# Order of gelu, gate product and next block in the feed-forward up stage of a hybrid encoder step

## The chip, the cores and the metric

One launch on one Trainium2 chip, the same program on all 8 cores. The metric is the device time of the slowest core in microseconds (us), as the median of several runs. Each core has five engines with an instruction stream each: TensorE (PE, matmuls), VectorE (DVE), ScalarE (ACT), GpSimd (POOL) and SyncE (SP, which issues DMAs). They wait for each other through semaphores only.

## The reference, cut to what matters

The kernel computes one encoder layer: a mixer (state space, pooling and memory attention branches, gated and merged), a residual, and then a feed-forward part with a causal depthwise convolution of width 3:

```python
def conv_ffn(h, buf, w_ffn_up, w_dw, b_dw, w_ffn_down):
    L = h.shape[1]
    up = h @ w_ffn_up
    a, g = jnp.split(up, 2, axis=-1)
    ext = jnp.concatenate([buf.astype(a.dtype), a], axis=1)
    conv = ext[:, 0:L] * w_dw[0]
    for k in range(1, CONV_W):
        conv = conv + ext[:, k:k + L] * w_dw[k]
    conv = conv + b_dw
    act = jax.nn.gelu(conv) * g
    return act @ w_ffn_down, ext[:, -(CONV_W - 1):]
...
    h2 = rmsnorm(x, p['g_pre2'])
    f, conv_new = conv_ffn(h2, conv_buf, p['w_ffn_up'], p['w_dw'], p['b_dw'], p['w_ffn_down'])
    x = x + rmsnorm(f, p['g_post2'])
```

The model width is 1024 and the feed-forward width `D_FF` is 2816, that is 22 blocks of 128 channels. There are two prompts of 8192 tokens and 16 sample streams of 16 tokens.

## The kernel before, in words

Each core has a quarter of one prompt. A first part of the program (to about 500 us) rebuilds the state that the core's own stretch starts from; then the core's own tokens run in four tiles: tiles 0, 1 and 3 of 520 columns each, and tile 2 of 496 prompt columns and two sample streams of 16, 528 in all. Channels lie on partitions, tokens along the free dimension, so one block is 128 x 520.

For each tile, `back` does the gates, branches, output projection and residual, and `ffn` the feed-forward. `ffn` has an up stage of 22 blocks (`NFF`), named by `jq` here and in the text, and a down stage of 8 output groups, between which the scan and attention work of the next tile is put.

In the up stage each block goes through these steps:

- PE (`ffn`, by `group`, L538) makes two groups of 16 matmuls: `("a", j, jq)`, the convolution's input, and `("gt", j, jq)`, the factor g. Each result lies in one of four PSUM slots of two banks, taken in turn (`slot_op`). With four slots and two groups a block, the group `gt` of block jq+2 takes the slot that `gt` of block jq had, and `a` of jq+2 that of `a` of jq. Before it opens a slot, PE waits until all readers of the former tenant are done.
- ACT (`ffn`) waits for `a`, copies the two history columns into the work buffer `ab` (L1280), copies `a` from PSUM behind them (L1287; in tile 0 a small piece of 8 columns is scaled by L1285 first), writes the third tap with the bias into `cb` (L1292), and keeps the last two columns as history (L1297). In tile 2 each of these is three instructions, for the prompt's two halves and for the samples. "The copies" means these four steps together. When they are done the `a` slot is free.
- DVE (`ffn`) waits for the freed `a` slot and adds the other two taps in place: L1893 and L1896, each a product with a per-channel scalar and an addition over 520 columns.
- ACT (`gelu`, L1260, and L1263 for the samples in tile 2) waits for the second tap (`s_c2`), and for the reader of the `tb` buffer of three blocks before, and writes gelu to `tb`.
- DVE (`gate`, L1885) waits for `gt` and gelu (`s_gl`) and multiplies both into `actT`, which frees the `gt` slot.

`ab` and `cb` are double (by `jq % 2`), `tb` is triple. The order on each engine is the order in which the code is written. In the kernel before, ACT does the copies of block jq and then gelu of block jq-1; DVE does both taps of jq and then the gate product of jq-1. After the loop both do gelu and gate product of block 21.

In tiles 0 to 2, PE also puts two matmul groups for the next tile's pooling (`pool_mm`) behind the block 0; they take two slots as well, which makes `gt` of block 1 take the slot of `gt` of block 0. DVE scales them (`yp_out`, L1676) after the taps of block 0. After block 21 PE does `chunk_turn` (L730, two slots of 16 transposes; the first takes the slot of `a` of block 20, the second the one of `gt` of block 20), and then the first down group, `dn` 0 (44 matmuls, L538), whose k-steps read `actT` in the order of the blocks. Tile 3 has neither, and `dn` 0 follows the last `gt`. ACT reads each `dn` group by L1324.

Of the kernel before, what the change touches and what calls it, by code (L numbers as in the profile page):

```python
# [130 lines left out]
def build(M):  # L131
# [260 lines left out]
    def full_wait(eng, key):  # L392
        ap, s, k, fr = full_at[key]
        eng.wait_ge(s, k)
        return ap, fr

    def freed(eng, key):
        s, k = free_at[key]
        eng.wait_ge(s, k)
# [599 lines left out]
    def edge_pieces(t):  # L999
        if t["j"]:  # L1000
            return a_pieces(t)
        return [("half", 0, 8, HC), ("half", 8, t["hn"], HC + 8), ("half", t["hn"], t["n"], HC + t["hn"])]
# [13 lines left out]
    def act_prog(ac):  # L1016
# [3 lines left out]
        def halves(buf, t):  # L1020
            return buf[:, 0:t["n"]].rearrange("p (a b) -> p a b", a=2)
# [230 lines left out]
        def gelu(t, jq):  # L1252
            j, n = t["j"], t["n"]
            u = NFF * j + jq
            ac.wait_ge(s_c2, u + 1)
            if u >= 3:
                freed(ac, ("gt",) + divmod(u - 3, NFF))
            n0 = t["segs"][0]["n"]
            o = u % 3
            ins = ac.activation(out=tb[:, o, 0:n0], in_=cbuf[jq % 2][:, HC:HC + n0], func=AF.Gelu)  # L1260
            if len(t["segs"]) > 1:
                ao = t["segs"][1]["ao"]
                ins = ac.activation(out=tb[:, o, n0:n].rearrange("p (a b) -> p a b", a=2),  # L1263
                                    in_=cbuf[jq % 2][:, ao:ao + 36].rearrange("p (a b) -> p a b", a=2)[:, :, 0:16], func=AF.Gelu)
            ins.then_inc(s_gl, 1)

        def ffn(t):
            j, n, hn = t["j"], t["n"], t["hn"]
            for jq in range(NFF):
                u = NFF * j + jq  # L1270
                ap, fr = full_wait(ac, ("a", j, jq))
                if jq == 0:
                    full_wait(ac, ("ys", j, 1))
                if u == 0:
                    ac.wait_ge(s_const["ch"], 16)
                if u >= 2:
                    ac.wait_ge(s_c2, u - 1)
                ab = abuf[jq % 2]
                for sg in t["segs"]:
                    ins = ac.copy(out=ab[:, sg["ao"] - HC:sg["ao"]], in_=ahist[:, jq, sg["sid"], :])  # L1280
                ins.then_inc(s_ahi, 1)
                for i, pc in enumerate(edge_pieces(t)):
                    src, dst = a_views(t, pc, ap, ab)
                    if j == 0 and i == 0:
                        ac.activation(out=dst, in_=src, func=AF.Identity, scale=hflag).then_inc(fr, 1)  # L1285
                    else:
                        ac.copy(out=dst, in_=src).then_inc(fr, 1)  # L1287
                if u >= 2:
                    ac.wait_ge(s_gl, u - 1)
                for i, pc in enumerate(a_pieces(t)):  # L1290
                    src, dst = a_views(t, pc, ap, cbuf[jq % 2])
                    ac.activation(out=dst, in_=src, func=AF.Identity, scale=prm[:, P_WDW + jq * 3 + 2:P_WDW + jq * 3 + 3],  # L1292
                                  bias=prm[:, P_BDW + jq:P_BDW + jq + 1]).then_inc(fr, 1)
                ac.wait_ge(s_ahi, u + 1)
                for sg in t["segs"]:
                    hf, c = divmod(sg["c0"] + sg["n"] - HC, hn)
                    ac.copy(out=ahist[:, jq, sg["sid"], :], in_=ap[:, hf, c:c + HC]).then_inc(fr, 1)  # L1297
                if jq:
                    gelu(t, jq - 1)
            gelu(t, NFF - 1)  # L1300
            ac.preload_act_table_set(LNEXP)
            nt = mains[j + 1] if j + 1 < NM else None
            for ot in range(8):
                if nt is not None:
                    if ot == 0:
                        ac.wait_ge(s_gl, NFF * (j + 1))
                        zc_out(nt, 0)
                        zc_out(nt, 1)
                    elif ot == 1:
                        u_out(nt)  # L1310
                    elif ot == 2:
                        probs(nt, 0)
                    elif ot == 3:
                        q_out(nt)
                        inv_den(nt, 0)
                    elif ot == 4:
                        probs(nt, 1)
                    elif ot < 7:
                        inv_den(nt, ot - 4)
                        probs(nt, ot - 3)  # L1320
                    else:
                        inv_den(nt, 3)
                ap, fr = full_wait(ac, ("dn", j, ot))
                ac.copy(out=halves(m2T[:, ot, :], t), in_=ap[:, :, 0:hn]).then_inc(fr, 1)  # L1324
                freed(ac, ("dn", j, ot))
                square(m2T[:, ot, 0:n], n)
# [49 lines left out]
        for t in mains:  # L1376
            back(t)
            ffn(t)
# [5 lines left out]
    def dve_prog(v):  # L1384
# [491 lines left out]
        def ffn(t):  # L1876
            j, n, hn, W = t["j"], t["n"], t["hn"], t["aw"]

            def gate(jq):
                ap, fr = full_wait(v, ("gt", j, jq))  # L1880
                v.wait_ge(s_gl, NFF * j + jq + 1)
                if jq == 0 and j + 1 < NM:
                    full_wait(v, ("pool", j + 1, 1))
                    v.wait_ge(s_phs, sum(len(u["segs"]) for u in mains[:j + 2]))
                v.tensor_tensor(out=halves(actT[:, jq, :], t), in0=ap[:, :, 0:hn], in1=halves(tb[:, (NFF * j + jq) % 3, :], t),  # L1885
                                op=ALU.mult).then_inc(fr, 1)

            for jq in range(NFF):
                u = NFF * j + jq
                ab, cb = abuf[jq % 2], cbuf[jq % 2]  # L1890
                wd = [prm[:, P_WDW + jq * 3 + k:P_WDW + jq * 3 + k + 1] for k in range(3)]
                freed(v, ("a", j, jq))
                m = mark(v.scalar_tensor_tensor(out=cb[:, HC:W], in0=ab[:, HC - 1:W - 1], scalar=wd[1], in1=cb[:, HC:W],  # L1893
                                                op0=ALU.mult, op1=ALU.add))
                v.wait_ge(s_dv, m)
                v.scalar_tensor_tensor(out=cb[:, HC:W], in0=ab[:, HC - 2:W - 2], scalar=wd[0], in1=cb[:, HC:W],  # L1896
                                       op0=ALU.mult, op1=ALU.add).then_inc(s_c2, 1)
                if jq == 0 and j + 1 < NM:
                    yp_out(mains[j + 1])
                if jq:  # L1900
                    gate(jq - 1)
            gate(NFF - 1)
            if j + 1 < NM:
                front_rest(mains[j + 1])
# [498 lines left out]
```

## Time and profile before

| | |
|---|---|
| median of three runs | 1576.63 us (1573.4, 1576.63, 1641.15) |
| the profiled execution, device time | 1569.6 us |
| its span, slowest core (7) | 1567.8 us |
| spans of the eight cores | 1559.4 to 1567.8 us |
| granted TensorE clock, mean of each core | 0.893 to 0.902 |
| busy, core 7: PE, DVE, ACT, POOL | 1228.7, 750.8, 628.4, 359.4 us |

All rows are of core 7, with times in us from the span's start. Lines such as L1893 are lines of the kernel before. A busy time of PE includes the overlap of matmuls that follow each other. The four up stages lie at about 542 to 642, 830 to 927, 1121 to 1229 and 1410 to 1501 us, so they are about a quarter of the span.

### The profile page before, as it was taken

How to read it: one execution, taken by the hardware profiler on the slowest of the kernel's cores; microseconds unless marked ns; L12 is line 12 of the kernel's file. 1: busy time of each engine (PE TensorE's matmuls, PEld its weight loads, DVE VectorE, ACT ScalarE, POOL GpSimd, SP SyncE). 2: the span in 40 equal slices, each digit the busy share in tenths (PEclk: the TensorE clock that was granted, in tenths of full speed). 3: DMA queues.
4: the chain of work that ended last, by engine and by line, in shares of the span. 5: the costliest groups of instructions: out<-in, count | busy, mean ns of one | idle time of the engine just before them, and what ended most of it. 6: DMA issues, size and time to landing. Idle time of an engine off the chain costs nothing.

```text
span 1567.8 us, 29292 instructions; the slowest of 8 cores (1559.4 to 1567.8 us)
## 1 busy us (share of the span) xinstructions
PE 1228.7 (78%) x10368; PEld 950.8 (61%) x10368; DVE 750.8 (48%) x1573; ACT 628.4 (40%) x1332; POOL 359.4 (23%) x425
## 2 busy tenths in 40 slices
PE   2889966639136789989986998799588989959993
PEld 0456733427125467767864786588367766837782
DVE  6766784472102545364355545722734364335522
ACT  3544432313013445533452543245366533354531
POOL 1668430421111400003440000232400003430003
PEclk9999987859667899999997999899799998979997
DMA  9766958279999923335331333253133234222331
GB/s 168 130 108 95 132 108 163 84 85 174 130 123 165 184 90 129 110 116 212 106 132 54 135 102 115 108 200 125 55 108 127 94 108 173 95 81 96 140 120 69
DMA packets 33582, 190.12 MB, mean 121 GB/s; under 512 B 9088, under 2 KB 9984, under 8 KB 19200
## 3 DMA queue, kind: packets, MB, share of 16 engines
q1 hardware_dynamic: 26288, 143.68, 27.3%
q0 software_dynamic: 7152, 44.57, 21.8%
q8 instruction: 86, 1.41, 0.3%
q14 instruction: 56, 0.46, 0.1%
HBM read 223.56 MB, written 39.65 MB: 168 GB/s over the span
## 4 chain that ended last, share of the span: by engine, by line
PE 56%; DVE 14%; issue 10%; ACT 7%; POOL 5%; another core or an unknown queue 4%; DMA 2%; DVEq 0%; ACTq 0%; POOLq 0%; SPq 0%
PE ps L538 43%; ACT s_arena L1292 2%; PE ps L581 2%; DVE s_arena L1893 2%; PE ps L572 2%; DVE s_arena L1885 2%; PE ps L831 2%; DMA s_arena<-wsrc 2%; POOL s_arena L2062 2%; DVE s_arena L1783 2%; PE ps L829 1%; PE ps L552 1%; PE ps L730 1%; ACT s_arena L1287 1%
## 5 line engine op out<-in xcount | busy, mean ns | idle before, releaser
L538 PE MATMUL ps<-s_arena,s_wA 128*128 128x260 bf16 (+1 forms) x6784 | 847.2, 283 | 198.0 <-DMA s_wB<-wbf 71.0
L538 PEld LDWEIGHTS ps<-s_arena,s_wA 128*128 128x128 bf16 x6784 | 666.3, 100 | 353.5 <-issue 235.0
L2062 POOL TENSOR_TENSOR s_arena<-s_arena 128x520 f32<-128x520 f32 (+1 forms) x64 | 103.1, 1642 | 743.1 <-DVE s_arena L1817 743.1
L1825 DVE SCALAR_TENSOR_TENSOR s_arena<-s_arena,ps 128x520 f32<-128x520 f32 (+1 forms) x96 | 66.9, 697 | 270.6 <-PE ps L538 136.1
L1173 ACT ACTIVATE s_arena<-ps,s_hbias 128x520 f32<-128x520 f32 (+1 forms) x96 | 66.8, 698 | 234.8 <-PE ps L538 234.7
L1893 DVE SCALAR_TENSOR_TENSOR s_arena<-s_arena,s_prm 128x520 f32<-128x520 f32 (+1 forms) x88 | 67.2, 764 | 182.2 <-ACT s_ahist L1297 182.2
L1817 DVE SCALAR_TENSOR_TENSOR s_arena<-s_arena,s_prm,s_rstd 128x520 f32<-128x520 f32 (+1 forms) x64 | 81.5, 1321 | 99.3 <-ACT s_rstd L1052 98.8
L1280 ACT COPY s_arena<-s_ahist 128x2 f32<-128x2 f32 x132 | 21.3, 192 | 211.0 <-PE ps L538 208.0
L1029 ACT ACTIVATE s_sq<-s_arena 128x520 bf16<-128x520 f32 (+1 forms) x128 | 78.9, 635 | 46.6 <-DMA s_arena<-xT 19.0
L1292 ACT ACTIVATE s_arena<-ps,s_prm 128x520 f32<-128x520 f32 (+1 forms) x132 | 81.5, 661 | 0.0
L572 PE MATMUL ps<-s_arena,s_wA 128*128 128x512 bf16 x192 | 49.3, 406 | 31.3 <-ACT s_arena L1337 30.8
L1896 DVE SCALAR_TENSOR_TENSOR s_arena<-s_arena,s_prm 128x520 f32<-128x520 f32 (+1 forms) x88 | 67.2, 764 | 9.5 <-DVE s_arena L1893 0.5
L1324 ACT COPY s_arena<-ps 128x520 f32<-128x520 f32 (+1 forms) x32 | 19.0, 595 | 129.5 <-PE ps L538 129.5
L552 PE MATMUL ps<-s_sq,s_onesb 128*128 128x260 bf16 (+1 forms) x256 | 50.7, 293 | 22.9 <-ACT s_sq L1029 21.3
L1885 DVE TENSOR_TENSOR s_arena<-ps,s_arena 128x520 bf16<-128x520 f32 (+1 forms) x88 | 61.1, 695 | 1.2 <-ACT s_arena L1260 0.8
L1260 ACT ACTIVATE s_arena<-s_arena 128x520 bf16<-128x520 f32 (+1 forms) x88 | 58.8, 668 | 5.3 <-DVE s_arena L1896 5.3
L2102 POOL DMA_DIRECT2D wbf<-wsrc x34 | 17.7, 524 | 187.2 <-DVE s_arena L1825 146.0
L2074 POOL TENSOR_TENSOR s_arena<-s_arena 128x520 f32<-128x520 f32 (+1 forms) x32 | 41.3, 1292 | 83.6 <-DVE s_arena L1825 83.5
L581 PE MATMUL ps<-s_arena,s_wA 128*128 128x512 bf16 x192 | 53.0, 378 | 3.8 <-DVE s_arena L1608 3.8
L1287 ACT COPY s_arena<-ps 128x264 f32<-128x264 f32 (+3 forms) x154 | 55.6, 407 | 0.0
L1641 DVE SCALAR_TENSOR_TENSOR s_arena<-s_arena,s_prm,s_rstd 128x520 bf16<-128x520 f32 (+1 forms) x64 | 44.0, 759 | 21.6 <-ACT s_rstd L1052 21.1
L572 PEld LDWEIGHTS ps<-s_arena,s_wA 128*128 128x128 bf16 x192 | 18.6, 101 | 56.8 <-issue 38.9
(229 smaller groups left out, 1545.9 us busy)
## 6 DMA issues: line engine op xcount, KB each, us to landing
s_wA<-wbf SPq DMA_DIRECT2D x84, 1024.0 KB, 5.0
s_wA<-wbf SPq DMA_DIRECT2D x32, 704.0 KB, 4.1
wbf<-wsrc POOLq DMA_DIRECT2D x21, 1024.0 KB, 26.6
s_wA<-xpre POOLq DMA_DIRECT2D x12, 1024.0 KB, 11.7
s_wB<-wbf SPq DMA_DIRECT2D x20, 512.0 KB, 7.0
s_arena<-xT SPq DMA_DIRECT2D x3, 2080.0 KB, 13.2
yT<-s_arena SPq DMA_DIRECT2D x3, 2080.0 KB, 7.0
wbf<-wsrc POOLq DMA_DIRECT2D x8, 704.0 KB, 44.6
```

The costliest lines, as they stand in the source:

```text
L538: ins = pe.matmul(ap[:, hf, 0:hn], lh, rh[:, hf * hn:(hf + 1) * hn], start=kc == 0, stop=kc == kcn - 1)
L572: ins = pe.matmul(ap[:, :], xs[:, kc, q * 128:(q + 1) * 128], wing[:, kc, :], start=kc == 0, stop=kc == 7)
L581: ins = pe.matmul(ap[:, :], xs[:, kc, q * 128:(q + 1) * 128], wing[:, kc, :], start=kc == 0, stop=kc == 7)
L1029: ac.activation(out=sq[:, u % 3, 0:n], in_=src, func=AF.Square, scale=scale).then_inc(s_sq, 1)
L1287: ac.copy(out=dst, in_=src).then_inc(fr, 1)
L1292: ac.activation(out=dst, in_=src, func=AF.Identity, scale=prm[:, P_WDW + jq * 3 + 2:P_WDW + jq * 3 + 3], bias=prm[:, P_BDW + jq:P_BDW + jq ...
L1817: v.scalar_tensor_tensor(out=dst[:, 0:n], in0=m2T[:, ot, 0:n], scalar=prm[:, gofs + ot:gofs + ot + 1], in1=rstd[:, i % 2, 0:n], op0=ALU.mu ...
L1825: v.scalar_tensor_tensor(out=halves(dst, t), in0=halves(tA[:, ot % 4, :], t), scalar=1.0, in1=ap[:, :, 0:hn], op0=ALU.add, op1=ALU.mult).t ...
L1885: v.tensor_tensor(out=halves(actT[:, jq, :], t), in0=ap[:, :, 0:hn], in1=halves(tb[:, (NFF * j + jq) % 3, :], t), op=ALU.mult).then_inc(fr, 1)
L1893: m = mark(v.scalar_tensor_tensor(out=cb[:, HC:W], in0=ab[:, HC - 1:W - 1], scalar=wd[1], in1=cb[:, HC:W], op0=ALU.mult, op1=ALU.add))
L1896: v.scalar_tensor_tensor(out=cb[:, HC:W], in0=ab[:, HC - 2:W - 2], scalar=wd[0], in1=cb[:, HC:W], op0=ALU.mult, op1=ALU.add).then_inc(s_c2, 1)
L2062: po_.tensor_tensor(out=x[:, ot, 0:n], in0=x[:, ot, 0:n], in1=tf[:, u % 3, 0:n], op=ALU.add).then_inc(s_x2, 1)
```

## The change

On ACT, `gelu(t, jq - 1)` is called ahead of the copies of block jq instead of behind them. On DVE, `gate(jq - 1)` is called ahead of the taps of block jq instead of behind them. Every instruction, its operands and its semaphores stay; only the place in the two streams is another. PE, POOL and SP are untouched.

```diff
@@ -1268,6 +1268,8 @@
             j, n, hn = t["j"], t["n"], t["hn"]
             for jq in range(NFF):
                 u = NFF * j + jq
+                if jq:
+                    gelu(t, jq - 1)
                 ap, fr = full_wait(ac, ("a", j, jq))
                 if jq == 0:
                     full_wait(ac, ("ys", j, 1))
@@ -1295,8 +1297,6 @@
                 for sg in t["segs"]:
                     hf, c = divmod(sg["c0"] + sg["n"] - HC, hn)
                     ac.copy(out=ahist[:, jq, sg["sid"], :], in_=ap[:, hf, c:c + HC]).then_inc(fr, 1)
-                if jq:
-                    gelu(t, jq - 1)
             gelu(t, NFF - 1)
             ac.preload_act_table_set(LNEXP)
             nt = mains[j + 1] if j + 1 < NM else None
@@ -1889,6 +1889,8 @@
                 u = NFF * j + jq
                 ab, cb = abuf[jq % 2], cbuf[jq % 2]
                 wd = [prm[:, P_WDW + jq * 3 + k:P_WDW + jq * 3 + k + 1] for k in range(3)]
+                if jq:
+                    gate(jq - 1)
                 freed(v, ("a", j, jq))
                 m = mark(v.scalar_tensor_tensor(out=cb[:, HC:W], in0=ab[:, HC - 1:W - 1], scalar=wd[1], in1=cb[:, HC:W],
                                                 op0=ALU.mult, op1=ALU.add))
@@ -1897,8 +1899,6 @@
                                        op0=ALU.mult, op1=ALU.add).then_inc(s_c2, 1)
                 if jq == 0 and j + 1 < NM:
                     yp_out(mains[j + 1])
-                if jq:
-                    gate(jq - 1)
             gate(NFF - 1)
             if j + 1 < NM:
                 front_rest(mains[j + 1])
```

The first place is ACT at the start of tile 1's up stage, blocks 0 to 2. In the order of before it reads as follows (L1280 to L1297 are the copies of a block, L1260 is gelu):

```order
L1280 COPY s_arena<-s_ahist 128x2
L1287 COPY s_arena<-ps 128x520
L1292 ACTIVATE s_arena<-ps,s_prm 128x520
L1297 COPY s_ahist<-ps 128x2
L1280 COPY s_arena<-s_ahist 128x2
L1287 COPY s_arena<-ps 128x520
L1292 ACTIVATE s_arena<-ps,s_prm 128x520
L1297 COPY s_ahist<-ps 128x2
L1260 ACTIVATE s_arena<-s_arena 128x520
```

In the changed kernel the same place on ACT reads like this, where the copies have lines two higher (L1282, L1289, L1294, L1299):

```order
L1282 COPY s_arena<-s_ahist 128x2
L1289 COPY s_arena<-ps 128x520
L1294 ACTIVATE s_arena<-ps,s_prm 128x520
L1299 COPY s_ahist<-ps 128x2
L1260 ACTIVATE s_arena<-s_arena 128x520
L1282 COPY s_arena<-s_ahist 128x2
L1289 COPY s_arena<-ps 128x520
L1294 ACTIVATE s_arena<-ps,s_prm 128x520
L1299 COPY s_ahist<-ps 128x2
L1260 ACTIVATE s_arena<-s_arena 128x520
```

Gelu of block 0 has moved ahead of the copies of block 1, and so on in each block.

The second place is DVE at the same start of tile 1's up stage. In the order of before it reads as follows (L1893 and L1896 are the two taps, L1676 scales the pooling groups, L1885 is the gate product):

```order
L1893 SCALAR_TENSOR_TENSOR s_arena<-s_arena,s_prm 128x520
L1896 SCALAR_TENSOR_TENSOR s_arena<-s_arena,s_prm 128x520
L1676 TENSOR_SCALAR s_ymp<-ps,s_prm 128x528 x2
L1893 SCALAR_TENSOR_TENSOR s_arena<-s_arena,s_prm 128x520
L1896 SCALAR_TENSOR_TENSOR s_arena<-s_arena,s_prm 128x520
L1885 TENSOR_TENSOR s_arena<-ps,s_arena 128x520
```

In the changed kernel the same place on DVE is this, with the taps at L1895 and L1898:

```order
L1895 SCALAR_TENSOR_TENSOR s_arena<-s_arena,s_prm 128x520
L1898 SCALAR_TENSOR_TENSOR s_arena<-s_arena,s_prm 128x520
L1676 TENSOR_SCALAR s_ymp<-ps,s_prm 128x528 x2
L1885 TENSOR_TENSOR s_arena<-ps,s_arena 128x520
L1895 SCALAR_TENSOR_TENSOR s_arena<-s_arena,s_prm 128x520
L1898 SCALAR_TENSOR_TENSOR s_arena<-s_arena,s_prm 128x520
```

The gate product of block 0, which frees the slot for `gt` of block 1, now stands ahead of the taps of block 1.

The third place is DVE at the end of tile 1's up stage, blocks 20 and 21, where before two gate products stand together:

```order
L1885 TENSOR_TENSOR s_arena<-ps,s_arena 128x520
L1893 SCALAR_TENSOR_TENSOR s_arena<-s_arena,s_prm 128x520
L1896 SCALAR_TENSOR_TENSOR s_arena<-s_arena,s_prm 128x520
L1885 TENSOR_TENSOR s_arena<-ps,s_arena 128x520 x2
L1717 TENSOR_SCALAR s_arena<-ps 66x2x32x16 x2
```

In the changed kernel one of the two stands ahead of the last taps:

```order
L1885 TENSOR_TENSOR s_arena<-ps,s_arena 128x520
L1895 SCALAR_TENSOR_TENSOR s_arena<-s_arena,s_prm 128x520
L1898 SCALAR_TENSOR_TENSOR s_arena<-s_arena,s_prm 128x520
L1885 TENSOR_TENSOR s_arena<-ps,s_arena 128x520
L1717 TENSOR_SCALAR s_arena<-ps 66x2x32x16 x2
```

The gate product of block 20, which frees the slot of the second half of `chunk_turn`, has moved ahead of the taps of block 21 (L1717 reads the turned chunks).

## Rows read from the trace of the kernel before

**Rows 1.** Waits of the whole span: engine, line, waited for: total us, times, longest us.

```profile
PE ps L538 <- DVE s_arena L1885: 42.2, 45, 5.0
```

**Rows 2.** Timeline, tile 1, mid-stage: start us, us, engine, line, xcount [idle before, releaser].

```profile
900.96 0.19 ACT L1280 COPY s_arena<-s_ahist 128x2 f32<-128x2 f32 x1 [1.61 <-PE ps L538]
...
901.29 7.32 PE L538 MATMUL ps<-s_arena,s_wA 128*128 128x260 bf16 x64 [0.48 <-DVE s_arena L1885]
...
902.48 0.76 DVE L1893 SCALAR_TENSOR_TENSOR s_arena<-s_arena,s_prm 128x520 f32<-128x520 f32 x1 [1.34 <-ACT s_ahist L1297]
...
903.35 0.76 DVE L1896 SCALAR_TENSOR_TENSOR s_arena<-s_arena,s_prm 128x520 f32<-128x520 f32 x1
904.03 0.69 DVE L1885 TENSOR_TENSOR s_arena<-ps,s_arena 128x520 bf16<-128x520 f32 x1
...
909.08 7.32 PE L538 MATMUL ps<-s_arena,s_wA 128*128 128x260 bf16 x64 [0.48 <-DVE s_arena L1885]
```

**Rows 3.** Timeline, tile 1, blocks 0 to 2 of the up stage.

```profile
839.16 1.44 DVE L1676 TENSOR_SCALAR s_ymp<-ps,s_prm 128x528 bf16<-128x528 f32 x2
841.21 0.19 ACT L1280 COPY s_arena<-s_ahist 128x2 f32<-128x2 f32 x1 [3.80 <-PE ps L538]
...
845.12 8.93 PE L538 MATMUL ps<-s_arena,s_wA 128*128 128x260 bf16 x64 [4.06 <-DVE s_arena L1885]
850.62 0.19 ACT L1280 COPY s_arena<-s_ahist 128x2 f32<-128x2 f32 x1 [7.44 <-PE ps L538]
```

**Rows 4.** Windows of tile 2: stretch, its us, busy by engine, granted clock, DMA.

```profile
1136.80:1141.80 5.00, 4.93 (x23) 3.36 (x24) 0.00 (x0) 0.00 (x0) 0.00 (x0) 0.50 0.16 20
...
1150.00:1227.00 77.00, 65.21 (x562) 53.44 (x559) 38.23 (x54) 51.89 (x244) 0.00 (x0) 1.00 0.33 116
```

**Rows 5.** Timeline, tile 0, block 1, and the end of the up stage.

```profile
553.80 0.19 ACT L1280 COPY s_arena<-s_ahist 128x2 f32<-128x2 f32 x1 [4.12 <-PE ps L538]
...
555.54 0.76 DVE L1893 SCALAR_TENSOR_TENSOR s_arena<-s_arena,s_prm 128x520 f32<-128x520 f32 x1 [2.31 <-ACT s_ahist L1297]
...
643.72 2.11 PE L730 MATMUL ps<-s_identb,s_arena 128*65 128x128 bf16 x16 [0.27 <-DVE s_arena L1885]
...
645.67 5.08 PE L538 MATMUL ps<-s_arena,s_wA 128*128 128x260 bf16 x44
```

**Rows 6.** Timeline, tile 1, end of the up stage.

```profile
926.73 0.76 DVE L1896 SCALAR_TENSOR_TENSOR s_arena<-s_arena,s_prm 128x520 f32<-128x520 f32 x1
...
927.64 0.64 ACT L1260 ACTIVATE s_arena<-s_arena 128x520 bf16<-128x520 f32 x1 [1.34 <-DVE s_arena L1896]
...
928.38 0.70 DVE L1885 TENSOR_TENSOR s_arena<-ps,s_arena 128x520 bf16<-128x520 f32 x1 [0.28 <-ACT s_arena L1260]
...
930.32 5.08 PE L538 MATMUL ps<-s_arena,s_wA 128*128 128x260 bf16 x44
```

**Rows 7.** Timeline, tile 2, copies, taps and both gelus; the first down group.

```profile
1127.33 0.38 ACT L1280 COPY s_arena<-s_ahist 128x2 f32<-128x2 f32 x3 [10.54 <-PE ps L538]
...
1132.00 0.38 ACT L1280 COPY s_arena<-s_ahist 128x2 f32<-128x2 f32 x3 [2.31 <-PE ps L538]
...
1134.18 0.69 ACT L1260 ACTIVATE s_arena<-s_arena 128x496 bf16<-128x496 f32 x1
1134.45 0.78 DVE L1893 SCALAR_TENSOR_TENSOR s_arena<-s_arena,s_prm 128x532 f32<-128x532 f32 x1 [1.68 <-ACT s_ahist L1297]
1134.70 0.29 ACT L1263 ACTIVATE s_arena<-s_arena 128x32 bf16<-128x32 f32 x1
...
1165.73 7.36 PE L538 MATMUL ps<-s_arena,s_wA 128*128 128x264 bf16 x64 [1.42 <-DVE s_arena L1885]
...
1232.98 5.11 PE L538 MATMUL ps<-s_arena,s_wA 128*128 128x264 bf16 x44
```

**Rows 8.** Timeline, tile 3, block 1, last gate product, first copy of the down stage.

```profile
1420.97 0.19 ACT L1280 COPY s_arena<-s_ahist 128x2 f32<-128x2 f32 x1 [3.40 <-PE ps L538]
...
1503.57 0.70 DVE L1885 TENSOR_TENSOR s_arena<-ps,s_arena 128x520 bf16<-128x520 f32 x1 [0.28 <-ACT s_arena L1260]
1506.18 0.59 ACT L1324 COPY s_arena<-ps 128x520 f32<-128x520 f32 x1 [1.41 <-PE ps L538]
```

## The prediction, written before the changed kernel ran

> **What bounds the kernel now.** I read the table of waits first, because the change moves no work and can only move waits. In the whole span PE stands still for the gate product L1885 for 42.2 us in 45 waits, the longest 5.0 us [rows 1]. The reader should ask which of those waits the new order ends.
>
> Then I read the timeline of one steady stretch in tile 1 [rows 2]. PE does 64 matmuls (two blocks) in 7.32 us, so it needs 3.66 us a block. But it starts such a run of 64 at 901.29 and the next at 909.08, each time after 0.48 us of waiting for L1885: 7.79 us for two blocks, 3.90 a block. The reason is the chain behind the gate product. `gt` of block jq+1 needs the slot of `gt` of jq-1, so it needs the gate product of jq-1. That product stands behind both taps of jq on DVE, those behind the copies of jq on ACT, and those behind `a` of jq on PE. From the start of the copies (900.96) to the end of the gate product (904.03 + 0.69) it is 3.76 us; PE starts 0.15 later and needs 3.66 us for `gt` and the next `a`; with the hand-over from PE to ACT of about 0.1 us that is 7.7 of the 7.79. So the loop goes by two blocks at a time: PE waits in one, and the other is covered.
>
> The same chain is much dearer once in tiles 0 to 2. In tile 1 the pooling groups use up two slots, so `gt` of block 1 waits for the gate product of block 0, which before stands behind the copies and taps of block 1: PE idles 4.06 us, and then needs 8.93 us for 64 matmuls instead of 7.32, so the copies of block 1 and block 2 lie 9.41 us apart (841.21, 850.62) [rows 3]. Tile 2 shows how that comes: in the 5 us after its idle time of this kind the granted clock is 0.50, the lower of TensorE's two levels [rows 4].
>
> Last, the end of the stage: the second `chunk_turn` slot waits for the gate product of block 20 (at 643.72 in tile 0), 16 transposes take 1.95 us, and `dn` 0 starts at 645.67 [rows 5].
>
> **What the change removes.** Gelu and gate product of jq-1 no longer wait for `a`, copies and taps of jq. So PE's slots come free about one block earlier: the 0.48 us waits of the steady loop, the 4 to 5 us waits at block 1, and the wait in `chunk_turn` go.
>
> **What the change adds.** A new chain without PE in it: ACT can't start the copies of jq+1 before gelu of jq, gelu of jq needs the taps of jq on DVE, and they need the copies of jq. Before, copies and taps of neighbouring blocks could overlap; now one block after the other goes ACT, DVE, ACT. Its length, start to start:
>
> - copies to first tap: 1.52 (900.96 to 902.48) [rows 2]
> - first to second tap: 0.87 (902.48 to 903.35) [rows 2]
> - second tap to gelu, where ACT was idle and waited for nothing else: 0.91 (926.73 to 927.64) [rows 6]
> - gelu to the next copies: no row shows that pair without a wait for PE. A gelu of 0.64 us that must end first gives 0.64 as the upper bound. In tile 2 a gelu of 0.69 us is followed after 0.52 by the next ACT instruction, 0.17 before its end [rows 7]; the same lead here gives 0.47 as the lower one. I take 0.55, between them.
>
> The sum is 3.85 us a block. DVE's part fits beside it: the gate product of jq starts 0.74 after gelu (927.64 to 928.38) [rows 6] and lasts 0.69, so it ends 1.43 after gelu's start, before the next taps are due (0.55 + 1.52 = 2.07). PE needs 3.66, so the new chain is the bound, by 0.19, and gains only 0.05 a block on the old 3.90. What is late next after the PE wait is thus ACT's turn. PE will still wait about 0.2 us in each block for a gate product.
>
> **Tile 1.** The start: the gate product of block 0 can go when the pooling groups are scaled, at 839.16 + 1.44 = 840.60; it ends at 841.3, PE starts `gt` of block 1 at about 841.4 and has `a` of block 2 at 845.1. The chain from the copies of block 1 (841.21 + 3.85 = 845.06) says the same. So 5.6 us are gained here against 850.62, the half-speed stretch included, since PE no longer idles ahead of it. Block 21's copies start at 841.21 + 20 x 3.85 = 918.2. The end: the gate product of block 20 ends 1.52 + 0.87 + 0.91 + 0.74 + 0.69 = 4.73 after the copies of block 20, PE starts 0.15 later, that is 1.03 after the copies of block 21, and `dn` 0 another 1.95 later: 918.2 + 2.98 = 921.2, against 930.32 before [rows 6]. Gain 9.1 us. `dn` 0 reaches its last k-step nearly 5 us on, 7.8 after these copies; the last gate product is done 4.73 after them, so it isn't waited for.
>
> **Tile 0.** The copies have one instruction more; to the first tap it is 1.74 (553.80 to 555.54) [rows 5], so the chain is 4.07. Block 21 at 553.80 + 20 x 4.07 = 635.2, `dn` 0 at 638.2 against 645.67. Gain 7.5 us.
>
> **Tile 2.** Three instructions for each copy step, and two gelus. Copies to first tap 2.45 (1132.00 to 1134.45), 0.52 from the first gelu to the second, and the second, of 0.29, to the next copies 0.19 (bounds 0.12 and 0.29, by the same reasoning) [rows 7]: 2.45 + 0.87 + 0.91 + 0.52 + 0.19 = 4.94 a block. Now the pace there is two blocks in 8.78 us (7.36 of PE and 1.42 of waiting), 4.39 a block [rows 7], so here the new chain is the longer one. It starts at block 0: 1127.33 + 21 x 4.94 = 1231.1 for block 21. The gate product of block 20 ends 5.66 after that block's copies, PE starts at 5.81, 0.87 after the copies of block 21; `dn` 0 at 1231.1 + 0.87 + 1.95 = 1233.9 against 1232.98. Loss 0.9 us: what is won at block 1 and at the end is paid back, at 0.55 a block, by the blocks between.
>
> **Tile 3.** No pooling groups and no `chunk_turn`. Block 21 at 1420.97 + 20 x 3.85 = 1498.0; the last gate product starts 4.04 later, at 1502.0, and ends at 1502.7. Now `dn` 0 has to wait for it at its last k-step and ends at about 1503.1, so that ACT copies it at 1503.2 against 1506.18 [rows 8]. Gain 3.0 us.
>
> **Sum.** 7.5 + 9.1 - 0.9 + 3.0 = 18.7 us. The rest of the program is untouched, and after `dn` 0 PE sets the pace of ACT and DVE, so I count the gain as whole. In tile 1 the first work there that could be late is ACT's copy of the turned chunks: gelu of 21 starts 3.30 after the copies of 21, and before, the last gate product (928.38) came 1.9 before `dn` 0, now it will come 1.1 after it; the turned chunks are needed only when `dn` 0 is over, 5 us later. The profiled execution took 1569.6 us (span 1567.8 and 1.8 around it), so it would take 1550.9. The median of the runs shown, 1576.63, lies 7.0 above it; against that median the forecast is 1558.
>
> **A rule that speaks against it.** In the long middle of tile 2 the clock stays at 1.00, though PE waits again and again for slots and is busy for 65.2 of 77 us [rows 4]. The Trainium skill, page "TensorE: Matmul & The Clock Gate", section "A second HAM failure mode: psum-queue depth-cycling", tells of a kernel whose turns through PSUM banks left PE idle between matmul groups so often that its clock swung between the two levels. By that rule, the more regular waits of the new order could bring the lower level. The trace doesn't agree so far, at the old waits.
>
> **Rivals.**
>
> (a) The hand-over costs more. If the copies start only when gelu has ended, each block costs 0.09 more, in tile 2 0.10: 60 x 0.09 + 21 x 0.10 = 7.5 us; and if besides each instruction stretches by some hundredths beside the other engine, 3 more. Gain 8 to 11, 1566 to 1569. For it: a gelu beside DVE takes 0.69 and not 0.64 at places. Against: in the new order DVE is idle while gelu runs.
>
> (b) The gain at the joint is lost in the down stage, which then starts by the last gate product and not by PE. That product moves from 928.38 to 922.2 in tile 1, from 1503.57 to 1502.0 in tile 3; in tiles 0 and 2, taking it 1.9 before `dn` 0, from 643.8 to 639.5 and from 1231.1 to 1236.0. Gain 4.3 + 6.2 - 4.9 + 1.6 = 7.2, about 1569. For it: DVE and ACT have the turned chunks to read. Against: the 5 us of `dn` 0 cover that.
>
> (c) The new chain is shorter than I count, and PE's 3.66 becomes the bound. Most that could bring: 40 blocks by 0.19, 20 in tile 0 by 0.41 and the bound of 0.08 in tile 2's two hand-overs (21 x 0.15): 7.6 + 8.2 + 3.2 = 19, gain 38, 1539. Against: it needs starts well before the results that they read.
>
> (d) Slower: the clock. In tile 2, PE will idle about 1.3 us in each block of 4.94 (it needs 3.68, half of the 7.36). If that brings the lower level, matmuls go as between 1136.8 and 1141.8, 23 in 4.93 us [rows 4], 0.214 each: 32 are 6.9 us, PE becomes the bound, and each block costs 2.0 more: 41 us, net 22 slower, 1599. It decides only when the level falls in tile 2; in tiles 0, 1 and 3 the idle time of 0.2 to 0.4 a block is no more than now. If it fell in all four, 60 blocks at about 3 us come on top: 1780. Against: the idle time of 1.42 us [rows 7] lies in the stretch with the clock at 1.00 [rows 4]; those of 4 and 5 us came ahead of slow matmuls.
>
> **How the numbers follow.** The forecast as counted: 0.68, 1558 with its own 1553 to 1564. (a) 0.12, 1568. (b) 0.08, 1569. (c) 0.06, of it half beyond 2%. (d) 0.05, of it three fifths beyond 2% (tile 2 with part of the others, or with a lasting effect). The remaining 0.01 is no change at all. A measurement of this kernel can tell about 2% (31.5 us) from no change; so faster 0.03, within 2% 0.94, slower 0.03. The bounds of the hand-over alone, 0.47 and 0.64, are 6 us faster and 8 us slower; with the run-to-run difference of some 3 us and (a) and (b), the range is 1547 to 1573.
>
> **What would show it.** Right: the first taps of tiles 1 and 3 come every 3.85 us evenly, where now two blocks take 7.79; in tile 0 every 4.07, in tile 2 every 4.94; PE's wait at block 1 falls from 4 to 5 us to under 0.5 and the 64 matmuls after it take about 7.3 with its waits apart; in tile 1 `dn` 0 starts 1.1 us ahead of the last gate product and not 1.9 behind it; ACT's copies wait for the second tap or nothing, not for PE. Wrong: first taps below 3.7 or above 4.0 in tiles 1 and 3; a granted clock under 0.95 in tile 2's middle; `dn` 0 early but the next tile's gates no earlier than the last gate product allows.

## The result and the profile after

The changed kernel takes 1553.83 us (1549.95 to 1557.52, four runs) against 1575.22 us for the kernel before (1573.4 to 1641.15, four runs): the ratio is 0.9868, with a 95% interval of 0.9824 to 0.9911. Some runs, such as the one of 1641.15 us, fall in a slower state in which the cores of one die show a lower clock, and the ratios leave them out. A second measurement (`e7_changed_again` below) gave 0.9896, 0.9872 to 0.9919. So it is some 1.0 to 1.3% faster. The forecast was 1558 us, 1.2% below the median shown.

The profiled execution took 1550.2 us, with spans of 1531.8 to 1548.4 us and mean granted clocks of 0.900 to 0.907. In the page of its slowest core (1), these are the groups of the two engines that the change touches (columns: busy, mean ns | idle time before them and what ended it):

```profile
L1260 ACT ACTIVATE s_arena<-s_arena 128x520 bf16<-128x520 f32 (+1 forms) x88 | 55.6, 632 | 167.2 <-DVE s_arena L1898 167.2
L1895 DVE SCALAR_TENSOR_TENSOR s_arena<-s_arena,s_prm 128x520 f32<-128x520 f32 (+1 forms) x88 | 67.2, 764 | 89.7 <-ACT s_ahist L1299 89.7
L1885 DVE TENSOR_TENSOR s_arena<-ps,s_arena 128x520 bf16<-128x520 f32 (+1 forms) x88 | 61.7, 701 | 78.4 <-ACT s_arena L1260 57.7
```

ACT now stands still for DVE's second tap (L1898), 167.2 us in all, and DVE for ACT's copies and gelu: two engines that wait for each other in turn. In the list of waits, the one on which the prediction began [rows 1] is now this:

```profile
PE ps L538 <- DVE s_arena L1885: 27.3, 36, 1.5
```

The total falls from 42.2 to 27.3 us, and the longest from 5.0 to 1.5.

To see where the time went, I measured each up stage on all eight cores from the start of ACT's copies of block 0 to ACT's first copy of the down stage (L1324 in both kernels). Medians over the cores in us, each from the two rows of the timeline that bound it (gains are taken before rounding):

| tile | before | after | gain | forecast gain |
|---|---|---|---|---|
| 0 | 102.6 | 94.8 | 7.7 | 7.5 |
| 1 | 99.7 | 90.2 | 9.5 | 9.1 |
| 2 | 110.7 | 112.1 | -1.4 | -0.9 |
| 3 | 90.2 | 87.1 | 3.1 | 3.0 |
| sum | 403.2 | 384.3 | 18.9 | 18.7 |

**Steady loop, tile 1** (timeline, after; to hold against [rows 2]):

```profile
842.04 0.64 ACT L1260 ACTIVATE s_arena<-s_arena 128x520 bf16<-128x520 f32 x1 [1.88 <-DVE s_arena L1898]
842.58 0.17 ACT L1282 COPY s_arena<-s_ahist 128x2 f32<-128x2 f32 x1
...
842.78 0.70 DVE L1885 TENSOR_TENSOR s_arena<-ps,s_arena 128x520 bf16<-128x520 f32 x1 [0.89 <-ACT s_arena L1260]
...
844.09 0.76 DVE L1895 SCALAR_TENSOR_TENSOR s_arena<-s_arena,s_prm 128x520 f32<-128x520 f32 x1 [0.61 <-ACT s_ahist L1299]
844.95 0.76 DVE L1898 SCALAR_TENSOR_TENSOR s_arena<-s_arena,s_prm 128x520 f32<-128x520 f32 x1
845.86 0.64 ACT L1260 ACTIVATE s_arena<-s_arena 128x520 bf16<-128x520 f32 x1 [1.88 <-DVE s_arena L1898]
```

From gelu to gelu it is 3.82 us, as 0.54 to the next copies, 1.51 to the first tap, 0.86 to the second, 0.91 to the next gelu. No link has PE in it, and the copies of L1282 start with no idle time before them: `a` has long been there.

**Block 1, tile 1** (timeline, after; against [rows 3]):

```profile
830.20 0.69 DVE L1885 TENSOR_TENSOR s_arena<-ps,s_arena 128x520 bf16<-128x520 f32 x1
830.88 0.19 ACT L1282 COPY s_arena<-s_ahist 128x2 f32<-128x2 f32 x1 [1.49 <-PE ps L538]
...
831.03 8.21 PE L538 MATMUL ps<-s_arena,s_wA 128*128 128x260 bf16 x72 [0.29 <-DVE s_arena L1885]
...
834.92 0.19 ACT L1282 COPY s_arena<-s_ahist 128x2 f32<-128x2 f32 x1
```

The gate product of block 0 ends before the taps of block 1 exist. PE waits 0.29 us for it instead of 4.06 and then does 72 matmuls in 8.21 us, 0.114 each, where it had needed 8.93 for 64. The copies of blocks 1 and 2 are 4.04 us apart and not 9.41.

**End of the stage, tile 1** (timeline, after; against [rows 6]):

```profile
909.97 0.76 DVE L1898 SCALAR_TENSOR_TENSOR s_arena<-s_arena,s_prm 128x520 f32<-128x520 f32 x1
...
910.84 5.08 PE L538 MATMUL ps<-s_arena,s_wA 128*128 128x260 bf16 x44
910.88 0.64 ACT L1260 ACTIVATE s_arena<-s_arena 128x520 bf16<-128x520 f32 x1 [1.88 <-DVE s_arena L1898]
...
911.62 0.70 DVE L1885 TENSOR_TENSOR s_arena<-ps,s_arena 128x520 bf16<-128x520 f32 x1 [0.89 <-ACT s_arena L1260]
```

`dn` 0 starts 0.78 us ahead of the last gate product; before it was 1.94 behind it. It needs that product only in its last k-step and isn't held up: 44 matmuls in 5.08 us, as before.

**Tile 2** (timeline, after; against [rows 7]):

```profile
1162.45 0.62 ACT L1260 ACTIVATE s_arena<-s_arena 128x496 bf16<-128x496 f32 x1 [2.25 <-DVE s_arena L1898]
1162.97 0.21 ACT L1263 ACTIVATE s_arena<-s_arena 128x32 bf16<-128x32 f32 x1
1163.09 0.36 ACT L1282 COPY s_arena<-s_ahist 128x2 f32<-128x2 f32 x3
...
1165.52 0.77 DVE L1895 SCALAR_TENSOR_TENSOR s_arena<-s_arena,s_prm 128x532 f32<-128x532 f32 x1 [1.53 <-ACT s_ahist L1299]
1166.40 0.77 DVE L1898 SCALAR_TENSOR_TENSOR s_arena<-s_arena,s_prm 128x532 f32<-128x532 f32 x1
1167.32 0.62 ACT L1260 ACTIVATE s_arena<-s_arena 128x496 bf16<-128x496 f32 x1 [1.90 <-DVE s_arena L1898]
...
1169.02 3.20 PE L538 MATMUL ps<-s_arena,s_wA 128*128 128x264 bf16 x27 [1.12 <-DVE s_arena L1885]
```

A block takes 4.87 us where two took 8.78, and PE idles 1.1 us in each. The window of its middle shows what the clock makes of that (stretch, its us, busy of PE, weight loads, DVE, ACT and POOL, granted clock, DMA; against [rows 4]):

```profile
1155.00:1210.00 55.00, 42.39 (x364) 34.59 (x362) 25.42 (x34) 33.02 (x158) 0.00 (x0) 1.00 0.24 86
```

PE is busy for 42.39 of 55 us, and the clock stays at its upper level. It doesn't stay there to the end of the tile. Behind the last of these waits, the one between the two halves of `chunk_turn`, the granted clock is 0.50 for 3.4 us on seven of the eight cores. First core 1:

```profile
1212.89 2.16 PE L730 MATMUL ps<-s_identb,s_arena 128*65 128x128 bf16 x16 [1.05 <-DVE s_arena L1885]
1214.85 6.30 PE L538 MATMUL ps<-s_arena,s_wA 128*128 128x264 bf16 x44
```

The window there, in the same columns as above:

```profile
1214.00:1217.00 3.00, 3.00 (x19) 2.32 (x19) 1.64 (x3) 1.08 (x6) 0.00 (x0) 0.50 0.03 5
```

And core 2, the only one whose clock stayed up there:

```profile
1201.96 2.11 PE L730 MATMUL ps<-s_identb,s_arena 128*65 128x128 bf16 x16 [1.04 <-DVE s_arena L1885]
1203.91 5.11 PE L538 MATMUL ps<-s_arena,s_wA 128*128 128x264 bf16 x44
```

With the same wait ahead of it, `dn` 0 takes 6.30 us on core 1 and 5.11 on core 2. Tile 2's stage is 111.2 us on core 2 and 112.0 to 113.1 on the others.

**End of tile 3** (timeline, after; against [rows 8]):

```profile
1485.08 0.70 DVE L1885 TENSOR_TENSOR s_arena<-ps,s_arena 128x520 bf16<-128x520 f32 x1 [0.89 <-ACT s_arena L1260]
...
1485.93 2.29 PE L538 MATMUL ps<-s_arena,s_wA 128*128 128x260 bf16 x18 [1.00 <-DVE s_arena L1885]
```

Here alone `dn` 0 is held up by a gate product, 1.00 us before its last k-step. From the copies of block 21 to ACT's first copy of the down stage it is 5.34 us, and 5.2 was counted.

### The profile page after: what moved, and what is told of

The parts are those of the page before. It is cut to its first block, busy times and chain, and to the rows that moved or that the text cites. A ratio compares the mean times of both kernels' runs of the same rounds, so it can differ in the third digit from the quotient of the medians.

```text
span 1548.4 us, 29292 instructions; the slowest of 8 cores (1531.8 to 1548.4 us)
## 1 busy us (share of the span) xinstructions
PE 1224.1 (79%) x10368; PEld 949.5 (61%) x10368; DVE 760.6 (49%) x1573; ACT 626.4 (40%) x1332; POOL 359.5 (23%) x425
## 4 chain that ended last, share of the span: by engine, by line
PE 47%; DVE 18%; issue 11%; ACT 11%; POOL 5%; another core or an unknown queue 4%; DMA 2%; DVEq 0%; ACTq 0%; POOLq 0%; SPq 0%
PE ps L538 33%; ACT s_arena L1294 4%; DVE s_arena L1895 4%; DVE s_arena L1898 4%; PE ps L572 2%; PE ps L581 2%; DMA s_arena<-wsrc 2%; PE ps L831 2%; POOL s_arena L2062 2%; DVE s_arena L1783 2%; ACT s_arena L1289 2%; PE ps L829 1%; PE ps L552 1%; ACT s_arena L1282 1%
## 5 line engine op out<-in xcount | busy, mean ns | idle before, releaser
L1260 ACT ACTIVATE s_arena<-s_arena 128x520 bf16<-128x520 f32 (+1 forms) x88 | 55.6, 632 | 167.2 <-DVE s_arena L1898 167.2
L1895 DVE SCALAR_TENSOR_TENSOR s_arena<-s_arena,s_prm 128x520 f32<-128x520 f32 (+1 forms) x88 | 67.2, 764 | 89.7 <-ACT s_ahist L1299 89.7
L1885 DVE TENSOR_TENSOR s_arena<-ps,s_arena 128x520 bf16<-128x520 f32 (+1 forms) x88 | 61.7, 701 | 78.4 <-ACT s_arena L1260 57.7
L1294 ACT ACTIVATE s_arena<-ps,s_prm 128x520 f32<-128x520 f32 (+1 forms) x132 | 81.0, 656 | 0.0
L1898 DVE SCALAR_TENSOR_TENSOR s_arena<-s_arena,s_prm 128x520 f32<-128x520 f32 (+1 forms) x88 | 67.2, 764 | 9.9 <-DVE s_arena L1895 0.9
L1324 ACT COPY s_arena<-ps 128x520 f32<-128x520 f32 (+1 forms) x32 | 19.0, 594 | 118.2 <-PE ps L538 118.1
L1289 ACT COPY s_arena<-ps 128x264 f32<-128x264 f32 (+3 forms) x154 | 55.4, 405 | 0.0
L538 PE MATMUL ps<-s_arena,s_wB 128*128 128x260 bf16 (+1 forms) x384 | 50.1, 278 | 0.0
```

The source lines that it names most:

```text
L538: ins = pe.matmul(ap[:, hf, 0:hn], lh, rh[:, hf * hn:(hf + 1) * hn], start=kc == 0, stop=kc == kcn - 1)
```

## The experiments

The theory is that there are two chains. In the kernel before, PE's slots wait for a gate product that stands behind the copies and taps of a later block (a loop of two blocks). In the changed kernel ACT and DVE wait for each other (a loop of one block). The rivals are that one of the two moves alone makes the gain or that only both do, that PE is still the bound, and that other stretches gain. All kernels were timed against the kernel before on the same chip, which took 1570.7 us beside e1 to e4 and 1571.7 beside e5 to e7. "Stages" are tiles 0 to 3 as in the table, on core 1: before 102.5, 100.0, 110.5, 90.4, changed 94.8, 90.6, 113.0, 87.3.

| kernel | us | ratio to before (95%) | stages, core 1 |
|---|---|---|---|
| e1: gelu ahead only | 1582.5 | 1.007 (1.0047 to 1.0093) | 103.6, 100.4, 121.6, 90.2 |
| e2: gate product ahead only | 1535.5 | 0.9779 (0.9764 to 0.9793) | 92.9, 92.8, 100.9, 83.3 |
| e3: both, in block 1 only | 1558.2 | 0.9918 (0.9901 to 0.9934) | 97.1, 94.0, 104.9, 90.1 |
| e4: e2, and gelu ahead in block 1 | 1522.1 | 0.9686 (0.9672 to 0.9701) | 87.9, 87.6, 95.6, 83.1 |
| e5: changed, one tap left out | 1521.2 | 0.9676 (0.9644 to 0.9708) | 87.1, 87.4, 93.8, 83.4 |
| e6: e4, gelu ahead of the history copy | 1522.0 | 0.969 (0.9664 to 0.9717) | 87.8, 87.6, 93.8, 83.4 |
| e7: the changed kernel again | 1554.9 | 0.9896 (0.9872 to 0.9919) | 95.4, 90.8, 111.3, 87.6 |

**e1_act_only.** Against the kernel before:

```diff
             for jq in range(NFF):
                 u = NFF * j + jq
+                if jq:
+                    gelu(t, jq - 1)
                 ap, fr = full_wait(ac, ("a", j, jq))
...
-                if jq:
-                    gelu(t, jq - 1)
```

> Only ACT's order is changed (gelu of jq-1 ahead of the copies of jq); the gate product stays behind the taps. Measure: time from the first copies of block 0 to ACT's first copy of a down group (before: 102.6, 99.5, 110.7, 90.1 us in tiles 0 to 3; changed: 94.9, 90.3, 112, 87.1). Theory (two chains: PE's slots wait for the gate product, ACT and DVE wait for each other): the gate product of block 0 still comes behind the taps of block 1, so PE's wait of about 4 us at block 1 stays, the steady pace of tiles 0, 1 and 3 stays near 3.9 to 4.05 us a block, and tile 2 goes by the new ACT-DVE chain of 4.87 against 4.39, 19 blocks by 0.48: stages 103, 99.5, 120, 90; 9 us slower than before, about 1584. Rival (an earlier gelu is what frees the slots, the gate product's place matters little): at least half of the gain, 1565 or less.

It is 11.8 us slower (0.5 to 0.9% by the interval), the stages within 1.6 us of those expected. The list of waits of its slowest core shows that nothing was won for PE:

```profile
PE ps L538 <- DVE s_arena L1885: 47.3, 61, 5.2
```

Tile 2 pays in full for the new chain, 4.87 us a block, and at its end the granted clock is 0.50 for 3.4 us on all eight cores, as in the changed kernel. Of the two moves, this one by itself costs; the rival by which gelu frees the slots falls.

**e2_dve_only.** Against the kernel before:

```diff
             for jq in range(NFF):
...
+                if jq:
+                    gate(jq - 1)
                 freed(v, ("a", j, jq))
...
-                if jq:
-                    gate(jq - 1)
```

> Only DVE's order is changed (gate product of jq-1 ahead of the taps of jq); gelu of jq-1 stays behind the copies of jq. Theory: ACT may again do the copies of jq while DVE has the taps of jq-1, so the ACT-DVE chain of 3.83 us is gone; the gate product ends 1.30 + 0.74 + 0.69 = 2.73 us after the copies start and not 3.76, so PE's loop of two blocks would be 2.73 + 0.15 + 3.66 + 0.1 = 6.64, under the 7.32 of its matmuls: PE is the bound, 3.66 a block in tiles 0, 1, 3, and 3.82 in tile 2. The wait at block 1 falls only from 4 to 3 us. Stages about 93.5, 92.5, 96, 85; 30 to 36 us faster than before, 1540 to 1545, so faster than the changed kernel. Rival (both moves are needed: DVE now stands waiting for a gelu that is still behind the copies, and the taps come late): no gain, 1570 to 1580, taps every 3.9 us or more.

It is 35.2 us faster than the kernel before, so about 19 us faster than the changed one: a part of the change beats the whole. Its timeline in tile 1 (core 3):

```profile
868.89 0.66 ACT L1260 ACTIVATE s_arena<-s_arena 128x520 bf16<-128x520 f32 x1
869.65 0.70 DVE L1885 TENSOR_TENSOR s_arena<-ps,s_arena 128x520 bf16<-128x520 f32 x1 [1.35 <-ACT s_arena L1260]
870.27 0.75 DVE L1895 SCALAR_TENSOR_TENSOR s_arena<-s_arena,s_prm 128x520 f32<-128x520 f32 x1
...
871.16 0.20 ACT L1280 COPY s_arena<-s_ahist 128x2 f32<-128x2 f32 x1 [1.62 <-PE ps L538]
...
874.74 0.19 ACT L1280 COPY s_arena<-s_ahist 128x2 f32<-128x2 f32 x1 [1.62 <-PE ps L538]
```

The pace is 3.58 us, ACT again waits for `a` from PE, and a copy step starts while DVE has the taps of the block before. DVE does stand still for gelu (1.35 us a block), as the rival said, but that isn't on the path. Two numbers of the expectation were off: tile 3's stage is 83.3 and not 85, and tile 2's is 100.9 and not 96. There PE waits 4.23 us at block 1 and not 3, with the slow matmuls behind it, and the pace is 3.92 and not 3.82:

```profile
1120.99 9.03 PE L538 MATMUL ps<-s_arena,s_wA 128*128 128x264 bf16 x64 [4.23 <-DVE s_arena L1885]
...
1130.51 7.36 PE L538 MATMUL ps<-s_arena,s_wA 128*128 128x264 bf16 x64 [0.49 <-DVE s_arena L1885]
...
1138.36 3.88 PE L538 MATMUL ps<-s_arena,s_wA 128*128 128x264 bf16 x33 [0.49 <-DVE s_arena L1885]
```

**e3_block1_only.** Against the kernel before, first on ACT and then on DVE:

```diff
+                if jq == 1:
+                    gelu(t, jq - 1)
                 ap, fr = full_wait(ac, ("a", j, jq))
...
-                if jq:
+                if jq > 1:
                     gelu(t, jq - 1)
...
+                if jq == 1:
+                    gate(jq - 1)
                 freed(v, ("a", j, jq))
...
-                if jq:
+                if jq > 1:
                     gate(jq - 1)
```

> Both moves, but for block 1 of each tile alone; all other blocks in the old order. Theory: the wait of 4 to 5 us at block 1 and the half-speed stretch behind it go in tiles 0 to 2 (5.6, 5.5, 6 us), the steady pace and the end stay as before: stages 97, 94, 104.5, 90; 17 us faster, 1558, with tile 2 much better than in the changed kernel. Rival (the gain comes from the steady loop and the end of the stage): under 6 us faster, 1570.

The stages are the expected ones to 0.5 us, on all eight cores, 17.2 us less in sum. The time is 12.5 us less. The difference lies outside of the up stages, in code that is the same: the slowest core of this profile began its first up stage at 551.2 us against 548.0 in the profile before, and the stretches from there on, up stages left out, take 618.8 us on the median core against 615.6. Why they do isn't shown. Block 1 by itself gives nearly all that the whole change gives, and without the loss in tile 2. After the short wait, PE is at full pace at once (core 1, tile 1):

```profile
829.92 0.19 ACT L1282 COPY s_arena<-s_ahist 128x2 f32<-128x2 f32 x1 [0.80 <-PE ps L538]
...
830.44 7.31 PE L538 MATMUL ps<-s_arena,s_wA 128*128 128x260 bf16 x64 [0.67 <-DVE s_arena L1887]
```

**e4_gate_ahead_gelu1.** Against e2, on ACT:

```diff
+                if jq == 1:
+                    gelu(t, jq - 1)
                 ap, fr = full_wait(ac, ("a", j, jq))
...
-                if jq:
+                if jq > 1:
                     gelu(t, jq - 1)
```

> The gate product ahead of the taps in all blocks (as in e2), gelu ahead of the copies in block 1 only. Theory: the PE-bound pace of e2 and no wait at block 1: stages about 91, 90, 93.5, 85; 43 us faster than before, 1532, the best of all. Rival (both moves needed everywhere): 17 us faster at most, 1558, as block 1 alone.

48.6 us faster than the kernel before, and some 32 faster than the changed one. The stages are 2 to 3 us shorter than expected in tiles 0, 1 and 3, and 2 longer in tile 2, which keeps the pace of e2 (7.85 us for two blocks, 1115.97 to 1123.82 on core 1).

**e5_one_tap_less.** Against the changed kernel; the tap `w_dw[1]` of the convolution is left out, so the feed-forward's output lacks it:

```diff
-                m = mark(v.scalar_tensor_tensor(out=cb[:, HC:W], in0=ab[:, HC - 1:W - 1], scalar=wd[1], in1=cb[:, HC:W],
-                                                op0=ALU.mult, op1=ALU.add))
-                v.wait_ge(s_dv, m)
                 v.scalar_tensor_tensor(out=cb[:, HC:W], in0=ab[:, HC - 2:W - 2], scalar=wd[0], in1=cb[:, HC:W],
                                        op0=ALU.mult, op1=ALU.add).then_inc(s_c2, 1)
```

> The changed kernel without the tap of the frame before (the first of DVE's two taps is left out, so the convolution has two taps in all). Theory (in the changed kernel the chain ACT, DVE, ACT sets the pace): a block's chain gets 0.87 us shorter, 2.96 us in tiles 1 and 3, so PE's 3.66 becomes the bound there and in tile 0, and tile 2 goes from 4.87 to 4.0 a block: stages about 88, 87, 94.5, 83.5 us against 94.9, 90.3, 112, 87.1; some 31 us faster than the changed kernel, 1522. Rival (PE and its slots still set the pace, the DVE work is covered): stages within 2 us of the changed kernel's, 1550.

One DVE instruction fewer on the chain, and the stages lose 7.6, 3.1, 19.2 and 3.9 us on core 1. In tile 2 a block takes 4.00 us (core 7, PE rows in turn):

```profile
1152.33 3.76 PE L538 MATMUL ps<-s_arena,s_wA 128*128 128x264 bf16 x32 [0.24 <-DVE s_arena L1885]
...
1156.33 3.76 PE L538 MATMUL ps<-s_arena,s_wA 128*128 128x264 bf16 x32 [0.24 <-DVE s_arena L1885]
```

4.87 less the 0.87 of a tap is 4.00. In the changed kernel the pace of tile 2 is the chain's, to a hundredth, and in the others PE takes over when the chain gets shorter. The rival that PE still sets the pace falls.

**e6_gelu_before_history.** Against e4, on ACT: the call of `gelu(t, jq - 1)` for jq > 1 comes ahead of the last copy step (`ahist`) instead of behind it.

```diff
+                if jq > 1:
+                    gelu(t, jq - 1)
                 ac.wait_ge(s_ahi, u + 1)
                 for sg in t["segs"]:
                     hf, c = divmod(sg["c0"] + sg["n"] - HC, hn)
                     ac.copy(out=ahist[:, jq, sg["sid"], :], in_=ap[:, hf, c:c + HC]).then_inc(fr, 1)
-                if jq > 1:
-                    gelu(t, jq - 1)
```

> e4 with gelu of jq-1 ahead of the copy of the last columns to the history (still behind the other copies of jq). In e4 tile 2's pace is 3.92 us a block, a PE loop of two blocks in 7.85 with the gate product in it. Theory: gelu comes 0.14 (one copy less ahead) to 0.46 us (the whole three) earlier in tile 2, the gate product with it, and the loop falls to near PE's 7.36: tile 2's stage from 95.6 to about 91.5, the others as in e4 (87.9, 87.7, 83.4); 4 us less than e4, 1518. Rival (tile 2 is bound by ACT's sum of instructions): 95.6 stays.

Tile 2's stage falls by 1.8 us, not by 4, and the total, 1522.0, can't be told from e4's 1522.1. The loop of two blocks went from 7.85 to 7.66 us (core 1):

```profile
1121.94 7.36 PE L538 MATMUL ps<-s_arena,s_wA 128*128 128x264 bf16 x64 [0.30 <-DVE s_arena L1887]
...
1129.60 6.57 PE L538 MATMUL ps<-s_arena,s_wA 128*128 128x264 bf16 x57 [0.30 <-DVE s_arena L1887]
```

The lower end of the expected step (0.14) was the true one: gelu starts 2.04 us after the first copy of the block whose copies it follows and not 2.18, since the three history copies start only some 0.05 us apart. The direction speaks for the theory, since a bound by ACT's sum would not have moved.

**e7_changed_again.** The changed kernel, as it is.

> The changed kernel once more, to narrow the interval. From the stage times (sum of the four: 18.8 us less than before) the theory expects 1.2% less, ratio 0.988; a rival by which the stretches between the up stages gain as well, as the wide interval up to 28 us allows, expects 0.984 or less.

The ratio of 0.9896 fits the 1.2% of the stages, and the interval leaves 0.984 out. Outside of the up stages, the stretches from the first up stage on take 615.6 us before, 615.3 in the first profile of the changed kernel and 612.4 in this one (medians of the cores, which lie between 610 and 618), so no gain there stands clear of these differences.

## Why the prediction was right, point by point

- **What bounds the steady loop before** (a loop of two blocks through the gate product). Borne out by e2, in which the gate product alone was moved, and the pace fell to 3.58 us, PE's own. In the kernel before, tile 1's copies start 3.58 and 4.21 us apart in turn, which is the loop of two blocks with one block covered. PE's share was counted too large, at 3.66, half of a run of 64: 72 matmuls take 8.21 us and 64 take 7.32, so 32 more of them cost 3.58. The new chain, measured at 3.82, exceeds that by 0.24 us a block and not by 0.19.
- **The new chain of 3.85 us.** Measured 3.82, so it gains 0.08 a block on the old 3.90 and not 0.05. The one link with no row, from gelu to the next copies, taken as 0.55 between 0.47 and 0.64, measured 0.54. Tile 0: 4.04 against 4.07, tile 2: 4.87 against 4.94 (in tiles 0, 2 and 3 one or two blocks of each core take about 0.3 longer), where the second gelu hands over in 0.12, the lower bound. That this chain is what bounds the changed kernel was shown by e5.
- **The wait at block 1.** Right in size where it was worked out, in tile 1 (0.29 us left on core 1, up to 0.69 on others); e3 shows it by itself, at 5.4 to 6.0 us a tile on core 1, half-speed stretch included. The sign named for it, a wait under 0.5 us in each tile, missed: in tile 2 it was 1.31 to 1.74 us on five cores, and in tile 0 1.18 on core 1, there since `a` of block 1 came earlier there than in the profile before, and the gate product was then held up by the two instructions of L1676.
- **The end of the stage.** From the copies of block 20 to ACT's first copy of the down stage it was 15.3, 14.7 and 11.2 us in tiles 0, 1 and 3, and is 12.2, 12.2 and 9.2. `dn` 0 in tile 1 starts 0.78 us ahead of the last gate product and not 1.1. The rival that this gain is lost in the down stage falls by the table, whose end point lies behind `dn` 0, and by the stretches outside of the up stages, which didn't grow (e7).
- **Tile 2.** The sign was right and the size nearly, a loss of 1.4 us against 0.9, but by errors that partly cancel, which is luck. The pace was 0.07 a block better than counted. Against that, the copies of block 1 started 5.71 us after those of block 0 (core 1) and not 4.94, as they still had to wait for `a`; one block took 5.22; and at the end the granted clock fell to 0.50 for 3.4 us on seven of the eight cores, a cost that the sum put at nothing. Where the clock stayed up, on core 2 and on four cores of e7, the stage is 111.2 to 111.3 us, so the loss is only 0.6. The terms that were mis-sized are the start of tile 2, for which the chain was taken from block 0 on, and the clock at its end.
- **The sum.** 18.9 us in the stages against 18.7. It lies that close because the small misses of the tiles offset each other. The total, 1553.83, is 4 us below the forecast, most of it from setting the forecast on the median of 1576.63 when the same kernel measured 1570.7 and 1571.7 later.
- **The rival by the clock.** It came true in small. In the middle of tile 2 the clock stayed at 1.00 with 1.1 us of idle time in each block, and there the waits cost only their own length. But at the end of the tile it fell once on seven of the eight cores, after waits no longer than those (1.05 to 1.12 us), and that cost about 0.8 to 1.2 us a core, not the 41 us of the rival. "TensorE: Matmul & The Clock Gate" in the Trainium skill, section "A second HAM failure mode: psum-queue depth-cycling", tells of a clock that swings between its two levels in a kernel that turns through its PSUM banks. This trace agrees in so far as waits of 1.1 us came ahead of one fall, and doesn't show the swinging to and fro. What sets the moment of the fall isn't shown. The single waits of 4 us and more at block 1 came ahead of slow matmuls in tiles 0 to 2 of every core before, and these are gone.
- **What the prediction didn't ask.** It took the change as one piece. Gelu ahead of the copies costs 12 us alone, the gate product ahead of the taps gives 35 alone; with gelu ahead only where a slot is short, it is 49.

## What to carry to other kernels

When two engines each do a late step of block n-1 and an early step of block n, look at each engine apart, and ask for each order which loop it closes. To put the late step first is good on the engine whose late step frees what a third engine waits for; it is bad on the one that then can't run ahead, since two engines that overlapped now take turns. Such a loop can be added up start to start from rows before anything is run, and compared with the time of the third engine per block. And one-time joints (here two extra groups that take slots behind block 0) can be worth more than the loop: treat them with an order of their own.

## What the runs showed of the hardware

- An ACT instruction that doesn't depend on the one before starts before that one has ended: after a gelu of 0.64 us the next copy starts 0.54 after its start, and after one of 0.21 us 0.12.
- After a single wait of PE of 4 to 5 us, the matmuls that follow ran at TensorE's lower clock level on every core (64 took 8.93 and 9.03 us in the rows shown, instead of 7.31 to 7.36). The waits of 3.2 to 3.35 us at block 1 of e2, in tiles 0 and 1, brought it in 13 of 16 cases, and single ones of up to 1.74 us at block 1 in no case. Waits of 1.1 us in every block of 4.87 left the clock at the upper level over 55 us, yet at the end of that tile it fell for 3.4 us on seven of eight cores.
- The eight cores of one run differ by more than many edits are worth: 17 us between the spans of the changed kernel's profile (1531.8 to 1548.4), while their up stages agree within 2 us. The metric is the slowest core, so stage times tell small effects apart where the total can't.
